# The attention's two-step places put one tile position earlier in a hybrid transformer block

## The chip, the cores and the metric

One core of a Trainium2 chip runs the whole block. The metric is the device time of one execution in microseconds (us), lower is better; the median of three runs is quoted. TensorE is PE in the profile (its weight loads are PEld), VectorE is DVE, ScalarE is ACT, GpSimd is POOL, SyncE (which issues most DMAs) is SP.

## What is computed

For 512 tokens of width 1024 (float32), with d = 1024, 16 query heads and 4 key/value heads of 64:

```
xn = rmsnorm(x);  zu, zv, q, k, va, ga, gb = split(xn @ w_in)
y_a = (gelu(zu) * (W_s @ layernorm(gelu(zv)) + b_s)) @ w_branch_a
att = softmax with sinks(q k^T / 8 - alibi, own and previous 64-chunk) @ va
y_b = att @ w_branch_b
h   = x + (sigmoid(ga) * y_a + sigmoid(gb) * y_b) @ w_out
out = rmsnorm(h + mixture_of_32_experts(rmsnorm(h)))     # top-1 group, top-2 experts
```

The change lies in the part that makes y_a and att. The experts' part, about half of the time, is not touched.

## The kernel before

The program is written out by hand for each engine: five instruction streams that meet at semaphores only, each stream strictly in its own order. There is no planner.

**Weights.** All projections use 34 weight units of 128x2048 float32, loaded by SP into two raw buffers in turn. Each unit is split into a high part (`whi`, one ACT copy, L1325) and a low part (`wlo`, one DVE subtraction, L1667), since a product of full accuracy is made of three matmuls (`three`, L718 to L722). On ACT and DVE alike `start_unit(c)` splits unit c+1. A "tall" tile (`tall_tile`, L790) is 24 matmuls of 512 columns into one PSUM bank: a 128x512 piece of a projection.

**Order of tiles around the change.** First four units (g = 0 to 7, one tile each of zu, tiles 20 to 27): PE makes the tile into bank 0 or 1, then four matmuls of spatial gating into bank 2 (L890, waits for `gate_used` g); ACT applies Gelu (`gate_tile`, L1331, into `gbuf`); DVE adds the gating bias (L1830), multiplies (L1833, which frees bank 2 through `gate_used`) and splits the result (L1835, L1836). Then four units u = 0 to 3 of 4 tiles each: two gate tiles (`act_tile`, tiles 28 + 2u + m, Tanh on ACT) and two branch tiles (number d = 2u + m) that all go into the one bank 2. A branch tile starts with `pe.wait_ge(gate_used, 8 + d)` (L904): DVE must have read the tile before it out of bank 2 with the product at L1851. Branch tile 2u also needs the split of its own unit (`lo_split`), as does gate tile m = 0. Behind unit 3 come the gate and branch tiles of the second branch (GB), whose branch tiles need the finished attention.

**Attention in places.** The attention is 16 steps (two groups of heads by 8 chunks of 64 tokens), worked in between these tiles. After each tile from some g on, all three engines call `attention_slot(s)`, here called place s. On PE an odd place below 17 issues nothing. An even place does two steps at once (L807 to L853): it waits for `scores_read` s (DVE has taken all scores up to step s - 1 out of the `by_side` banks), makes the scores of steps s and s + 1 (32 small matmuls, L822), the values of steps s - 5 and s - 4 (L838), and the transposes of the probabilities of steps s - 3 and s - 2 (L851). Place 17 holds values and transposes of the last steps, place 18 the last values (L838 alone), place 19 nothing. ACT (L1338) at place s copies the transposed probabilities (even s) and takes the exponential of step s: four `Exp` rows, each with a read of its sum. DVE (L1706) at every place s finishes step s - 1 (L1712 to L1715, waits for its exponential), reads the scores of step s (L1725), makes their negated maxima (L1732 to L1735, on which ACT's `Exp` waits), and at even s splits two attention results (L1743, L1744). Gelu and Exp are in different tables of ACT, so each change between them has an ACT_TABLE_LOAD; Exp and Tanh share one.

**Where the places stand before.** g = 5, 6, 7 hold places 0, 1, 2. In unit u, gate tiles are followed by places 3 + 4u and 4 + 4u, branch tiles by places 5 + 4u and 6 + 4u. So the even ("double") places stand after the second gate tile and after the second branch tile; on PE nothing stands between the two branch tiles of a unit, except in unit 3, where that is place 17.

Of the kernel before, what the change touches and what calls it, by code (L numbers as in the profile page):

```python
# [25 lines left out]
def build_block(nc, x, norm_mix_g, w_in, gate_bias, gmlp_ln_g, gmlp_ln_b, gmlp_w_s, gmlp_b_s,  # L26
# [190 lines left out]
    with ctx:  # L217
# [206 lines left out]
        def step_of(n):  # L424
            return n // CHUNKS, n % CHUNKS

        def turned_at(slot):
            steps = (slot - 3, slot - 2) if slot % 2 == 0 and slot <= STEPS else (slot - 2,) if slot == STEPS + 1 else ()
            return [n for n in steps if 0 <= n < STEPS]
# [6 lines left out]
        def group_of(step):  # L436
            return (step + 1) // 2 + 1
# [254 lines left out]
        def _(pe):  # L692
# [109 lines left out]
            def act_tile(c, m, a):  # L802

                pe.wait_ge(act_tile_read, a - 1)
                tall_tile(c, m, bank[a % 2][:, :], xnT_hi, xnT_lo, act_tile_done)
# [65 lines left out]
            for c in range(ZU, GA):  # L871
                for m in range(2):
                    g = 2 * (c - ZU) + m
                    act_tile(c, m, 20 + g)
                    if g == 0:
                        pe.wait_ge(wsT_ready, 1)
                        pe.wait_ge(act_tile_read, 20)
                        for j in range(2):
                            for t in range(TT):
                                mm = pe.transpose(bank[6 + j][:, t * P:(t + 1) * P], vaT[:, j, t * P:(t + 1) * P], ident[:, :])  # L880
                        mm.then_inc(va_psum, 1)
                        for j in range(2):
                            for t in range(TT - 1):
                                mm = pe.transpose(bank[4 + j][:, t * P:(t + 1) * P],
                                                  vaT[:, j, t * P + HD:(t + 1) * P + HD], ident[:, :])
                        mm.then_inc(va_psum, 1)
                    pe.wait_ge(ln_ready, TT)
                    pe.wait_ge(gate_used, g)
                    for b in range(TT):
                        mm = pe.matmul(bank[2][:, b * P:(b + 1) * P], v_tok[:, b, g * P:(g + 1) * P], wsT[:, g, :],  # L890
                                       start=True, stop=True)
                    mm.then_inc(sv_done, 1)
                    if g >= 5:
                        attention_slot(g - 5)

            for u in range(4):
                for m in range(2):
                    act_tile(GA + 2 * u, m, 28 + 2 * u + m)
                    attention_slot(3 + 4 * u + m)
                for m in range(2):  # L900
                    if u == 0 and m == 0:
                        pe.wait_ge(sp_ready, KT)
                    d = 2 * u + m
                    pe.wait_ge(gate_used, 8 + d)  # L904
                    tall_tile(GA + 2 * u + 1, m, bank[2][:, :], spT_hi, spT_lo, dve_tile_done)
                    attention_slot(5 + 4 * u + m)

            for u in range(4):
                for m in range(2):
# [404 lines left out]
        def _(act):  # L1314
# [12 lines left out]
            def start_unit(c):  # L1327
                if c + 1 < UNITS:
                    split_hi(c + 1)
# [8 lines left out]
            def attention_slot(s):  # L1338
                for step in turned_at(s):
                    _, n = step_of(step)  # L1340
                    keys = slice(0, P if n else HD)
                    act.wait_ge(turned, group_of(step))
                    if step >= 2:
                        act.wait_ge(pv_done, group_of(step - 2))
                    act.activation(probsT[step % 2][keys, :, :], bank[5 + step % 2][keys, :].rearrange("k (r q) -> k r q", r=REP),
                                   ACT.Copy).then_inc(probsT_ready, 1)
                if s < STEPS:
                    _, n = step_of(s)
                    act.wait_ge(negmax_ready, s + 1)
                    for r in range(REP):  # L1350
                        row = probs[s % 4][:, r, 0 if n else HD:]
                        act.activation(row, row, ACT.Exp, bias=neg_max[s % 2][:, r:r + 1],  # L1352
                                       accum_out=denom[s % 2][:, r:r + 1])
                    act.activation(sink_e[s % 2], sink_e[s % 2], ACT.Exp).then_inc(exp_done, 1)
# [65 lines left out]
            for c in range(ZU, GA):  # L1420
                if c < GA - 1:
                    start_unit(c)
                for m in range(2):
                    g = 2 * (c - ZU) + m
                    gate_tile(20 + g, ACT.Gelu)
                    if g in (5, 7):
                        start_unit(GA - 1 if g == 5 else GA)
                    if g >= 5:
                        attention_slot(g - 5)

            for u in range(4):
                if u:
                    start_unit(GA + 2 * u)
                for m in range(2):
                    j = 2 * u + m
                    gate_tile(28 + j, ACT.Tanh, bias=gate_b[:, j:j + 1], scale=0.5)
                    attention_slot(3 + 4 * u + m)
                start_unit(GA + 2 * u + 1)
                for m in range(2):
                    attention_slot(5 + 4 * u + m)  # L1440
            for u in range(4):
                start_unit(GB + 2 * u)
                for m in range(2):
# [199 lines left out]
        def _(dve):  # L1643
# [167 lines left out]
            for c in range(ZU, GA):  # L1811
                for m in range(2):
                    g = 2 * (c - ZU) + m
                    if m == (0 if c == GA - 1 else 1):
                        start_unit(c)
                    if g == 0:
                        dve.wait_ge(va_psum, 1)
                        for j in range(2):
                            last = dve.tensor_copy(va_even[:, :, j * P:(j + 1) * P],
                                                   bank[6 + j][:, :].rearrange("p (t c) -> p t c", t=TT))  # L1820
                        last.then_inc(va_ready, 1)
                        dve.wait_ge(va_psum, 2)
                        for j in range(2):
                            last = dve.tensor_copy(va_odd[:, :, j * P:(j + 1) * P],
                                                   bank[4 + j][:, 0:(TT - 1) * P].rearrange("p (t c) -> p t c", t=TT - 1))
                        last.then_inc(va_ready, 1)
                    dve.wait_ge(sv_done, g + 1)
                    dve.wait_ge(act_tile_read, 20 + g + 1)
                    dve.wait_ge(sp_ready, g)
                    then(dve.tensor_tensor(gated[:, :].rearrange("p (b i) -> p b i", b=TT),  # L1830
                                           bank[2][:, :].rearrange("p (b i) -> p b i", b=TT),
                                           gate_bs[:, g:g + 1, :].to_broadcast([P, TT, P]), ALU.add))
                    dve.tensor_tensor(gated[:, :], gbuf[g % 2][:, :], gated[:, :], ALU.mult).then_inc(gate_used, 1)  # L1833
                    dve.wait_ge(gate_used, g + 1)
                    then(dve.tensor_copy(spT_hi[:, g, :], gated[:, :]))  # L1835
                    dve.tensor_tensor(spT_lo[:, g, :], gated[:, :], spT_hi[:, g, :].bitcast(F32),  # L1836
                                      ALU.subtract).then_inc(sp_ready, 1)
                    if g >= 5:
                        attention_slot(g - 5)
            for u in range(4):  # L1840
                if u == 0:
                    start_unit(GA)
                for m in range(2):
                    attention_slot(3 + 4 * u + m)
                    if m == 0 and u:
                        start_unit(GA + 2 * u)
                for m in range(2):
                    d = 2 * u + m
                    dve.wait_ge(dve_tile_done, d + 1)
                    dve.wait_ge(act_tile_read, 28 + d + 1)  # L1850
                    dve.scalar_tensor_tensor(out=branch_a[:, d, :], in0=gbuf[d % 2][:, :], scalar=1.0, in1=bank[2][:, :],  # L1851
                                             op0=ALU.add, op1=ALU.mult).then_inc(gate_used, 1)
                    attention_slot(5 + 4 * u + m)
                    if m == 0:
                        start_unit(GA + 2 * u + 1)
            for u in range(4):
# [455 lines left out]
```

## Time and profile before

| | us |
|---|---|
| median of 3 runs (lowest to highest) | 897.48 (896.48 to 897.56) |
| the profiled execution, whole | 897.09 |
| its span on the core | 895.4 |
| mean granted TensorE clock | 0.979 of full |
| PE busy | 844.7 (94%) |
| DVE busy | 427.2 (48%) |
| ACT busy | 230.3 (26%) |

The 1.7 us between span and execution lie outside what the trace shows. The zu tiles with g = 4 to 7 run from 151.4 to 179.4 us of the span, the four units of gate and branch tiles from there to 292 us. In the timeline each row is start, duration, engine, line, operation, what it writes and reads, how many were merged, and in brackets the idle time of that engine just before and what ended it. Matmuls overlap: one with 512 columns is listed with 0.39 us, but the next starts 0.23 us after it.

### The profile page before, as it was taken

The page shows a single profiled execution, that of the slowest core. Times are in us where ns is not written, and L with a number is a line of the kernel's source. Part 1 is how long each engine was busy: PE and PEld are TensorE (multiplying, and loading weights), DVE is VectorE, ACT ScalarE, POOL GpSimd, SP SyncE. Part 2 cuts the span into 40 slices and gives each one's busy share as a digit, 9 for nine tenths or more (in the row PEclk, how much of TensorE's full clock was granted, in tenths as well). Part 3 has the DMA queues.
Part 4 walks back from the last instruction along what each step waited for, and adds up shares of the span by engine and source line. Part 5 has one row for each costly group of instructions (what it writes and reads, how often), then busy time and mean ns, then how long its engine had stood idle before and what let it go on. Part 6 is the DMA issues. An engine that isn't in the chain of part 4 may idle for free.

```text
span 895.4 us, 11442 instructions
## 1 busy us (share of the span) xinstructions
PE 844.7 (94%) x4635; PEld 550.3 (61%) x4635; DVE 427.2 (48%) x824; ACT 230.3 (26%) x423; POOL 7.6 (1%) x24
## 2 busy tenths in 40 slices
PE   8999999999999999999999969999994799999975
PEld 7888888877777888888834324544531353644632
DVE  5538325677765344436769244135133224335133
ACT  6322222464443222213304111110110100100114
POOL 0000000000000100000000000000000000000000
PEclk9999999999999999999999979999996899999998
DMA  8544312212122743695999999999999999999994
GB/s 298 143 94 111 104 51 94 94 48 95 48 95 49 229 130 94 238 399 232 370 374 372 401 427 430 427 427 427 426 429 429 426 428 427 429 426 427 427 410 184
DMA packets 72407, 250.01 MB, mean 279 GB/s; under 512 B 23032, under 2 KB 46624, under 8 KB 59168
## 3 DMA queue, kind: packets, MB, share of 16 engines
q1 hardware_dynamic: 71984, 248.18, 71.3%
q0 software_dynamic: 288, 1.05, 0.3%
q8 instruction: 38, 0.62, 0.3%
q14 instruction: 17, 0.14, 0.0%
q10 hardware_dynamic: 80, 0.02, 0.0%
HBM read 245.04 MB, written 4.20 MB: 278 GB/s over the span
## 4 chain that ended last, share of the span: by engine, by line
PE 87%; DMA 9%; DVE 2%; ACT 1%; issue 1%; SPq 0%; DVEq 0%; ACTq 0%
PE bank L1045 18%; PE bank L720 10%; PE bank L722 10%; PE bank L721 10%; PE bank L1104 8%; DMA R<-w_down 5%; DMA R<-w_up 3%; PE bank L749 2%; PE bank L748 2%; PE bank L747 2%; PE bank L1132 2%; PE bank L1009 2%; PE by_side L1009 2%; PE bank L1133 2%; PE bank L1091 2%; PE bank L851 1%
## 5 line engine op out<-in xcount | busy, mean ns | idle before, releaser
L1045 PE MATMUL bank<-R,packT 128*64 128x512 f32 (+1 forms) x972 | 184.7, 605 | 14.4 <-DMA R<-w_up 13.3
L1045 PEld LDWEIGHTS bank<-R,packT 128*64 128x64 f32 (+1 forms) x972 | 58.0, 128 | 123.3 <-issue 122.8
L1667 DVE TENSOR_TENSOR wlo<-raw,whi 128x2048 fp32r<-128x2048 f32 x33 | 75.5, 2288 | 84.8 <-ACT whi L1325 84.7
L720 PE MATMUL bank<-xnT_hi,whi 128*128 128x512 f32 x288 | 113.2, 393 | 0.0
L722 PE MATMUL bank<-xnT_hi,wlo 128*128 128x512 f32 x288 | 112.1, 389 | 0.0
L721 PE MATMUL bank<-xnT_lo,whi 128*128 128x512 f32 x288 | 112.1, 389 | 0.0
L1104 PE MATMUL bank<-R,actT 128*64 128x512 f32 (+1 forms) x384 | 76.4, 658 | 13.7 <-DMA R<-w_down 13.5
L1325 ACT ACTIVATE whi<-raw 128x2048 fp32r<-128x2048 f32 x33 | 63.1, 1912 | 68.4 <-PE by_side L722 33.8
L1104 PEld LDWEIGHTS bank<-R,actT 128*64 128x64 f32 (+1 forms) x384 | 23.0, 137 | 62.0 <-issue 61.3
L720 PEld LDWEIGHTS bank<-xnT_hi,whi 128*128 128x128 f32 x288 | 54.1, 188 | 11.3 <-issue 0.6
L722 PEld LDWEIGHTS bank<-xnT_hi,wlo 128*128 128x128 f32 x288 | 54.1, 188 | 11.3
L721 PEld LDWEIGHTS bank<-xnT_lo,whi 128*128 128x128 f32 x288 | 54.1, 188 | 10.9
L2156 DVE SCALAR_TENSOR_TENSOR y_lo<-bank,small,y_hi 128x512 fp32r<-128x512 f32 x26 | 19.3, 750 | 82.1 <-ACT y_hi L1541 82.1
L2165 DVE TENSOR_TENSOR h_tok<-bank,h_tok 128x512 f32<-128x512 f32 x84 | 52.2, 679 | 7.0 <-PE bank L1133 7.0
L1541 ACT ACTIVATE y_hi<-bank,small 128x512 fp32r<-128x512 f32 x26 | 17.8, 688 | 107.4 <-PE bank L1104 92.1
L2148 DVE TENSOR_TENSOR act_rows<-silu_g,bank 128x512 f32<-128x512 f32 x13 | 14.0, 1080 | 61.8 <-PE bank L1045 61.8
L2142 DVE TENSOR_REDUCE small<-bank 128x1 f32<-128x512 f32 x13 | 9.0, 690 | 71.1 <-PE bank L1062 71.1
L1536 ACT ACTIVATE actT<-by_side 128x512 f32<-128x512 f32 x13 | 7.8, 598 | 120.3 <-PE by_side L1069 120.3
L1132 PE MATMUL bank<-y_hi,onehotT 128*128 128x512 f32 x84 | 35.0, 417 | 1.4 <-ACT packT L1522 1.4
L1133 PE MATMUL bank<-y_lo,onehotT 128*128 128x512 f32 x84 | 33.0, 393 | 0.0
L1352 ACT ACTIVATE probs<-probs,small 128x128 f32<-128x128 f32 (+1 forms) x64 | 24.5, 387 | 23.1 <-DVE small L1735 23.1
L1528 ACT ACTIVATE silu_g<-bank 128x512 f32<-128x512 f32 x12 | 7.2, 597 | 83.5 <-PE bank L1045 83.5
(416 smaller groups left out, 1324.9 us busy)
## 6 DMA issues: line engine op xcount, KB each, us to landing
R<-w_up SPq DMA_DIRECT2D x27, 2048.0 KB, 20.8
R<-w_gate SPq DMA_DIRECT2D x25, 2048.0 KB, 20.8
R<-w_down SPq DMA_DIRECT2D x21, 2048.0 KB, 21.5
raw<-w_in SPq DMA_DIRECT2D x17, 1024.0 KB, 5.1
R<-w_down SPq DMA_DIRECT2D x12, 1024.0 KB, 14.3
R<-w_gate SPq DMA_DIRECT2D x14, 512.0 KB, 7.6
raw<-w_in SPq DMA_DIRECT2D x20, 256.0 KB, 4.6
R<-w_up SPq DMA_DIRECT2D x5, 1024.0 KB, 9.2
```

What stands on the lines that cost most here:

```text
L720: pe.matmul(dst, hi_w, hi_x, start=start, stop=False)
L721: pe.matmul(dst, hi_w, lo_x, start=False, stop=False)
L722: return pe.matmul(dst, lo_w, hi_x, start=False, stop=stop)
L1009: mm = pe.matmul(bank[PACK_BANKS[c // 2]][:, (c % 2) * 2 * P:(c % 2 + 1) * 2 * P], part[:, t, c, :], onehot[:, t, :], start=(t == 0 and pa ...
L1045: mm = pe.matmul(dst[s * w:(s + 1) * w, :], packT[:, side, c, s * w:(s + 1) * w], part_of(s, c) if part_of else slots[s // 2].tiles[s % 2] ...
L1104: mm = pe.matmul(bank[5 + n][s * w:(s + 1) * w, :], actT[:, c, s * w:(s + 1) * w], slots[s // 2].tiles[s % 2][:, c * D + n * 512:c * D + ( ...
L1132: pe.matmul(dst, onehotT[odd][:, t * P:(t + 1) * P], y_hi[:, n * 512:(n + 1) * 512], start=True, stop=False)
L1133: pe.matmul(dst, onehotT[odd][:, t * P:(t + 1) * P], y_lo[:, n * 512:(n + 1) * 512], start=False, stop=True).then_inc(line.spread_done, 1)
L1325: act.activation(whi[c % 2][:, :], raw[c % 2][:, :], ACT.Copy).then_inc(hi_split, 1)
L1352: act.activation(row, row, ACT.Exp, bias=neg_max[s % 2][:, r:r + 1], accum_out=denom[s % 2][:, r:r + 1])
L1667: dve.tensor_tensor(wlo[c % 2][:, :], raw[c % 2][:, :], whi[c % 2][:, :].bitcast(F32), ALU.subtract).then_inc(lo_split, 1)
L2165: dve.tensor_tensor(part, bank[spread_banks(line, i)[n][t]][:, :], part, ALU.add).then_inc(line.h_added, 1)
```

## The change

Every place is put one tile earlier. Place 0 stands at g = 4, places 1 to 3 at g = 5 to 7; gate tiles of unit u are followed by places 4 + 4u and 5 + 4u, branch tiles by 6 + 4u and 7 + 4u. The double places thus stand after the first gate tile and after the first branch tile. The place of the split calls (`start_unit`) in each stream, the tiles and all arithmetic stay as they are. The edit is the same in the three streams; after the last branch tile stands place 19, which is empty on every engine.

```diff
 # tensor (L893), scalar (L1428) and vector (L1838), behind each zu tile g
-                    if g >= 5:
-                        attention_slot(g - 5)
+                    if g >= 4:
+                        attention_slot(g - 4)
...
 # tensor (L896 to L906)
             for u in range(4):
                 for m in range(2):
                     act_tile(GA + 2 * u, m, 28 + 2 * u + m)
-                    attention_slot(3 + 4 * u + m)
+                    attention_slot(4 + 4 * u + m)
                 for m in range(2):
                     if u == 0 and m == 0:
                         pe.wait_ge(sp_ready, KT)
                     d = 2 * u + m
                     pe.wait_ge(gate_used, 8 + d)
                     tall_tile(GA + 2 * u + 1, m, bank[2][:, :], spT_hi, spT_lo, dve_tile_done)
-                    attention_slot(5 + 4 * u + m)
+                    attention_slot(6 + 4 * u + m)
...
 # scalar (L1431 to L1440) and vector (L1840 to L1855): the same two lines
-                    attention_slot(3 + 4 * u + m)
+                    attention_slot(4 + 4 * u + m)
...
-                    attention_slot(5 + 4 * u + m)
+                    attention_slot(6 + 4 * u + m)
```

## Rows read from the trace of the kernel before

**Rows 1.** The page: the chain that ended last, by engine.
```profile
PE 87%; DMA 9%; DVE 2%; ACT 1%; issue 1%; SPq 0%; DVEq 0%; ACTq 0%
```

**Rows 2.** TensorE's waits over the whole span: total, times, longest.
```profile
PE bank L720 <- DVE branch_a L1851: 2.3, 3, 0.8
```

**Rows 3.** The four units: length, busy PE, PEld, DVE, ACT, POOL; clock, DMA.
```profile
182.00:293.00 111.00, 108.66 (x694) 84.56 (x694) 75.61 (x166) 53.00 (x160) 0.00 (x0) 1.00 0.24 73
```

**Rows 4.** Timeline of PE, branch tiles 4 and 5, then place 14, tile 34.
```profile
256.20 0.39 PE L722 MATMUL bank<-spT_hi,wlo 128*128 128x512 f32 x1
257.37 0.50 PE L720 MATMUL bank<-spT_hi,whi 128*128 128x512 f32 x1 [0.78 <-DVE branch_a L1851]
257.71 0.40 PE L721 MATMUL bank<-spT_lo,whi 128*128 128x512 f32 x1
...
265.93 0.48 PE L720 MATMUL bank<-xnT_hi,whi 128*128 128x512 f32 x1
```

**Rows 5.** Timeline of PE, branch tile 6, places 17 and 18 (unit 3).
```profile
284.53 0.65 PE L838 MATMUL bank<-probsT,va_even 128*64 128x256 f32 x4
...
291.28 0.39 PE L722 MATMUL bank<-spT_hi,wlo 128*128 128x512 f32 x1
...
292.18 0.50 PE L720 MATMUL bank<-xnT_hi,whi 128*128 128x512 f32 x1
```

**Rows 6.** Timeline of PE, tile 28 begins, then place 4 behind tile 29.
```profile
179.44 0.48 PE L720 MATMUL bank<-xnT_hi,whi 128*128 128x512 f32 x1
...
190.53 1.10 PE L822 MATMUL by_side<-kT,qT 64*64 64x128 f32 x32
```

**Rows 7.** Timeline of DVE, from g = 5 to place 3.
```profile
160.57 2.29 DVE L1667 TENSOR_TENSOR wlo<-raw,whi 128x2048 fp32r<-128x2048 f32 x1
...
166.91 0.42 DVE L1725 SCALAR_TENSOR_TENSOR probs<-by_side,alibi 128x256 f32<-128x256 f32 x1
...
171.94 0.69 DVE L1830 TENSOR_TENSOR gated<-bank,gate_bs 128x512 f32<-128x512 f32 x1 [1.36 <-PE bank L890]
...
174.87 0.43 DVE L1715 TENSOR_TENSOR probs<-probs,small 128x256 f32<-128x256 f32 x1
...
180.99 0.69 DVE L1830 TENSOR_TENSOR gated<-bank,gate_bs 128x512 f32<-128x512 f32 x1 [3.78 <-ACT gbuf L1336]
...
184.53 0.68 DVE L1725 SCALAR_TENSOR_TENSOR probs<-by_side,alibi 128x512 f32<-128x512 f32 x1
...
189.66 0.68 DVE L1725 SCALAR_TENSOR_TENSOR probs<-by_side,alibi 128x512 f32<-128x512 f32 x1
```

**Rows 8.** Timeline of ACT: Exp of place 0, table load, Gelu (g = 6).
```profile
168.41 0.35 ACT L1352 ACTIVATE probs<-probs,small 128x64 f32<-128x64 f32 x1 [1.22 <-DVE small L1735]
...
169.96 1.28 ACT L1336 ACT_TABLE_LOAD   x1
171.26 0.60 ACT L1336 ACTIVATE gbuf<-bank 128x512 f32<-128x512 f32 x1
```

**Rows 9.** Timeline of DVE: product of branch tile 5, last value (place 14).
```profile
263.14 0.69 DVE L1851 SCALAR_TENSOR_TENSOR branch_a<-gbuf,bank 128x512 f32<-128x512 f32 x1 [0.69 <-PE bank L722]
...
267.92 0.42 DVE L1744 TENSOR_TENSOR attT_lo<-bank,attT_hi 128x256 fp32r<-128x256 f32 x1
```

**Rows 10.** Short stretches around two idle stretches, columns as in rows 3.
```profile
520.00:521.00 1.00, 0.00 (x0) 0.00 (x0) 1.00 (x2) 0.00 (x0) 0.00 (x0) 0.74 0.98 410
...
530.00:531.00 1.00, 1.00 (x12) 0.28 (x8) 0.00 (x0) 0.00 (x0) 0.00 (x0) 0.64 1.00 426
...
850.00:855.00 5.00, 3.46 (x16) 2.50 (x14) 4.63 (x8) 2.41 (x4) 0.00 (x0) 1.00 1.03 439
```

**Rows 11.** Timeline of PE: the two idle stretches in brackets.
```profile
498.57 7.07 PE L1045 MATMUL bank<-R,packT 128*32 128x512 f32 x64 [0.34 <-ACT packT L1518]
...
525.21 9.78 PE L1104 MATMUL bank<-R,actT 128*32 128x512 f32 x64 [7.64 <-DMA R<-w_down]
...
855.30 1.13 PE L1139 MATMUL bank<-h_tok,ident 128*128 128x512 f32 x2 [1.84 <-DVE h_tok L2165]
```

More of the change, by code:

```diff
@@ L1427, in _ @@
                         start_unit(GA - 1 if g == 5 else GA)
-                    if g >= 5:
-                        attention_slot(g - 5)
+                    if g >= 4:
+                        attention_slot(g - 4)
             for u in range(4):
@@ L1837, in _ @@
                                       ALU.subtract).then_inc(sp_ready, 1)
-                    if g >= 5:
-                        attention_slot(g - 5)
+                    if g >= 4:
+                        attention_slot(g - 4)
             for u in range(4):
@@ L1843, in _ @@
                 for m in range(2):
-                    attention_slot(3 + 4 * u + m)
+                    attention_slot(4 + 4 * u + m)
                     if m == 0 and u:
@@ L1852, in _ @@
                                              op0=ALU.add, op1=ALU.mult).then_inc(gate_used, 1)
-                    attention_slot(5 + 4 * u + m)
+                    attention_slot(6 + 4 * u + m)
                     if m == 0:
```

## The prediction

> **What bounds the kernel now.** I read the chain that ended last first: 87% of the span is PE [rows 1], so an edit counts by what it does to PE's idle time; a shorter DVE or ACT is worth nothing in itself. Then the window of the four units: 108.66 of 111.00 us are PE busy, at full granted clock [rows 3]. So at most 2.34 us can be won there without taking matmuls away, as the profile counts idle time. The waits of PE name one releaser inside that window: the product at L1851, 2.3 us in three waits [rows 2]. The timeline shows what one of them is. Branch tile 4 issues its last matmul at 256.20, branch tile 5 its first at 257.37, because both use bank 2 and DVE has to read it in between [rows 4]. Inside tiles a matmul follows the other after 0.23 us (two tiles and the step to place 4, from 179.44 to 190.53, are 11.09 us for 48 matmuls [rows 6]). In unit 3, where place 17 stands between the two branch tiles, PE goes on with it and shows no wait [rows 5]. What follows the four units hangs on PE's progress as well (later weight loads wait for tiles), so I let a shift at 292 us pass to the end one for one.
>
> **Part 1, the three seams of units 0 to 2.** The double place comes between product and next tile. From DVE's product to PE's next tile it is 2.79 us where a double place lies between (263.14 to 265.93) [rows 9, 4], so the product of 0.69 us is wholly hidden. The seam costs now 1.17 us from last to first matmul, and the one after it 0.34 (257.37 to 257.71) [rows 4], against 0.23 each: 0.94 + 0.11 = 1.05 us. Three of them: **-3.15 us**. The place itself costs PE what it cost before: the same matmuls, and as many changes between tile and place. Bounds: -2.3 (the profile's idle time alone [rows 2]) to -3.5 (three times the full 1.17). I take the gap between rows, as it counts the restart too.
>
> **Part 2, the seam of unit 3.** Place 17 moves ahead, behind tile 35, and place 18 takes its seat. It is short: from the last matmul of the tile before (291.28) to the first behind it (292.18) it is 0.90 us [rows 5], while DVE's product needs 1.17 [rows 4]. So a wait of 0.27 us comes here: **+0.3 us**, between 0 and 0.6.
>
> **Part 3, the start.** This is where the change may pay back what it wins. Even places do two steps, and PE's place 4 waits until DVE has taken the scores of step 3. Today it is just in time: DVE's read begins at 189.66, lasts 0.68 and ends at 190.34; PE starts at 190.53 [rows 7, 6]. Both sides now move.
>
> PE's side: the places 0 and 2 come before tile 28 in either order and place 3 gives PE nothing, so tile 28 begins at 179.44 again [rows 6]. Place 4 now follows after one tile. Half of 11.09 us later is 185.0 [rows 6], so PE asks 5.5 us sooner than today.
>
> DVE's side: place 0 stands at g = 4, so DVE begins it when the results of g = 4 are split, at 160.57, where the weight split of 2.29 us starts today [rows 7]. What follows is a chain through two engines. From the first score read of place 0 to ACT's Exp is 1.50 us (166.91 to 168.41), and from there to the next Gelu 2.85 (to 171.26), of which the table load is 1.28 [rows 7, 8]. The Gelu has to wait for this Exp, since ACT works in order, and DVE's gated addition waits for the Gelu, 0.68 later (171.94) [rows 7]. Done from 160.57 on: Exp at 162.07, Gelu of g = 5 at 164.92, gated addition of g = 5 at 165.60. The next round is today's from g = 6 to g = 7: 171.94 to 180.99, 9.05 us [rows 7], while PE has a tile about every 7 us, so PE's pace does not hold it. It gives g = 6 at 174.65. The round after that is longer by 0.26: DVE normalises 128x512 instead of the 128x256 of the first step (0.69 against 0.43 [rows 9, 7]; both are one DVE pass over such a tile). It gives g = 7 at 183.96. From the gated addition to the next score read are 3.54 us (180.99 to 184.53), and the read takes 0.68 [rows 7]: the scores of step 3 are taken at 188.18. PE can begin 0.1 to 0.2 us later (today 190.34 to 190.53), so at 188.3. The weight splits of DVE that stand at g = 5 and g = 6 (2.29 us each) fall into the time when DVE waits for the Gelu, as the 3.78 us of idle at 180.99 shows [rows 7]; they are free. The round trip thus is late by 188.3 - 185.0: **+3.3 us** of idle PE, once. Bounds: three rounds with some 0.5 us of error each, 1.8 to 4.8.
>
> The row shows the Gelu 0.02 us behind the end of its table load (169.96 + 1.28 to 171.26) [rows 8]. The Trainium skill (ScalarE: Activation LUTs, section What ACT_TABLE_LOAD costs) gives a drain of some 1.38 us beside the load of 1.28 for each change of table. By the page, the first change would make Part 3 an estimated 4.7 instead of 3.3; the trace has no such drain here, and the sum goes by the row.
>
> **Part 4, the rest of the streams.** Behind the first branch tile DVE now has the product, the double place and then the weight split for the next gate tile. Today the same product and double place stand behind the second branch tile: from 263.14 to 268.34 (267.92 + 0.42) [rows 9], 5.2 us. With the split of 2.29 [rows 7] it is 7.5 us, so ready 270.6 in the time of these rows. PE would want it after place and tile, at 265.93 [rows 4] + 5.5 = 271.4. The margin is 0.8 us in each unit, and it costs nothing while it holds. If it is gone, PE waits by what is missing. ACT has Tanh in the table of Exp, so its later places add no load. SP's loads wait for the splits; they move by a few us, against a full tile or more of slack, and the DMAs use 24% of their time in this window [rows 3]. POOL waits for the end of the attention, which comes sooner; what it then does is needed far later. PE's fixed work is unchanged.
>
> **Sum.** -3.15 + 0.3 + 3.3 = +0.45 us. The profiled execution took 897.09 (span 895.4), so it becomes 897.5; the median of the runs shown is 0.39 above it, so **897.9 us** for the median. That is no change: about 0.2% (1.8 us) is what a measurement of this kernel can tell from nothing. Own range from the bounds: 895.6 to 900.0, with the ends of all terms rarely together, so 896.2 to 899.4.
>
> **Rivals.** (a) The clock falls in the one long stall, and the kernel is slower. After 7.64 us of idle, from 517.57 to 525.21, the granted clock went from full to half level (1.2 GHz) inside the microsecond 520 to 521 (mean 0.74), so about 2.9 us after the last matmul, and came back at 530 to 531, over 5 us after the restart [rows 10, 11]. An idle of 1.84 us kept the clock (1.00 in its stretch) [rows 10, 11]. My stall of 3.3 us lies just beyond the one value and not far above the other. Price: the 64 matmuls after the long idle took 9.78 us, 64 alike at full clock 7.07 [rows 11], so 2.7 us, giving 900.6; by this one fall it decides from a stall of about 2.9 us on, perhaps not in each execution. For it: my number is above 2.9. Against it: it is one place only, and the bounds reach down to 1.8. The Trainium skill (TensorE: Matmul & The Clock Gate, section HAM oscillation — how this bites in real kernels) has the rule that idle gaps of the engine throttle it again; by that rule this case would be as here. Chance 0.22. (b) The seams are hidden and the start costs next to nothing, because DVE and ACT catch up in their idle times ahead of place 4: -3.15 + 0.3 = -2.9, giving 894.6. For it: DVE is idle for 3.78 us at g = 7; against it: that idle is the chain itself. Chance 0.09. (c) The margin of 0.8 us in Part 4 is gone by a further 0.5 to 1 us in each of three units: + 1.5 to 3 on top, about 900. Chance 0.06. (d) The change does not do what it says, that is, PE waits for the product behind the double place as well, since DVE comes late to it: +3.15, giving 901.0. Place 17 in unit 3 speaks against it [rows 5]. Chance 0.02.
>
> **Chances.** Forecast 0.61, (a) 0.22, (b) 0.09, (c) 0.06, (d) 0.02. Faster by over 0.2% needs below 895.7: (b), and nearly nothing of the forecast, 0.09. Slower needs above 899.3: most of (a), some of (c), (d) and the upper edge of the forecast, 0.26. Within 0.2%: 0.65. The range reaches from 895.8, where most of (b) is left out, to 901.0, which takes in (a) and (c).
>
> **What would show it.** In the profile after: no wait of PE on L1851 in units 0 to 2, and one of about 0.3 us ahead of branch tile 7; an idle PE of about 3.3 us ahead of L822 at some 185 us, released by DVE's L1725; one more pair of table loads on ACT; gated additions at about 165.6, 174.7 and 184.0; the granted clock at 1.00 behind the stall. It is wrong if this stall is under 1.5 us, if the clock falls behind it, or if PE waits for `wlo` ahead of gate tiles 30, 32 or 34.

## The result, and the profile after

The changed kernel took 900.12 us (median of 10 executions, 898.80 to 900.79) against 897.14 us of the kernel before on the same chip (10, 896.03 to 898.97): a ratio of 1.0031, 95% interval 1.0022 to 1.0041. It is slower by 2.8 us by that ratio, by 3.0 between the medians. I had forecast 897.9 and "no change"; the time lies inside the range, on the side of the first rival.

The profiled execution of the changed kernel took 899.53 us, with a span of 897.5. Its waits of PE over the whole span, of which these two belong to the changed stretch, answer to [rows 2]:

```profile
PE by_side L822 <- DVE probs L1725: 3.1, 1, 3.1
...
PE bank L720 <- DVE branch_a L1851: 0.2, 1, 0.2
```

The three waits on the product at L1851 are gone, 2.3 us in all; one of 0.2 us is left, and a new one of 3.1 us stands ahead of the scores. The seam of branch tiles 4 and 5, in the timeline of PE, for [rows 4]:

```profile
259.95 0.39 PE L722 MATMUL bank<-spT_hi,wlo 128*128 128x512 f32 x1
260.27 1.10 PE L822 MATMUL by_side<-kT,qT 64*64 64x128 f32 x32
261.31 0.65 PE L838 MATMUL bank<-probsT,va_even 128*64 128x256 f32 x4
261.79 0.60 PE L838 MATMUL bank<-probsT,va_odd 128*64 128x256 f32 x4
262.32 1.09 PE L851 MATMUL bank<-ident,probs 128*128 128x128 f32 x8
263.17 0.48 PE L720 MATMUL bank<-spT_hi,whi 128*128 128x512 f32 x1
```

Read it as: tile 4 ends, the double place fills PE without a bracket, tile 5 starts with no wait. The seam of branch tiles 6 and 7, where only the short place 18 stands, for [rows 5]:

```profile
288.52 0.39 PE L722 MATMUL bank<-spT_hi,wlo 128*128 128x512 f32 x1
288.84 0.65 PE L838 MATMUL bank<-probsT,va_even 128*64 128x256 f32 x4
289.69 0.50 PE L720 MATMUL bank<-spT_hi,whi 128*128 128x512 f32 x1 [0.20 <-DVE branch_a L1851]
```

From 288.52 to 289.69 is 1.17 us, against 0.90 around place 18 before. The start, in the timeline of PE around place 4, for [rows 6]:

```profile
184.56 0.39 PE L722 MATMUL bank<-xnT_hi,wlo 128*128 128x512 f32 x1
188.02 1.99 PE L822 MATMUL by_side<-kT,qT 64*64 64x128 f32 x32 [3.07 <-DVE probs L1725]
189.78 1.06 PE L838 MATMUL bank<-probsT,va_even 64*64 64x256 f32 x4
190.78 1.97 PE L851 MATMUL bank<-ident,probs 128*128 128x128 f32 x8
192.40 0.77 PE L720 MATMUL bank<-xnT_hi,whi 128*128 128x512 f32 x1
```

Two things are to be seen. PE waits for DVE's read of the scores of step 3. And what comes behind the wait is slow: 32 small matmuls are listed with 1.99 us, the same with 1.10 before. Short stretches of the same execution (length; busy PE, PEld, DVE, ACT, POOL; granted clock; DMA share and GB/s) give the reason, for [rows 10]:

```profile
184.00:186.00 2.00, 0.95 (x5) 0.45 (x3) 1.90 (x4) 1.98 (x2) 0.00 (x0) 1.00 0.01 4
186.00:188.00 2.00, 0.00 (x0) 0.00 (x0) 1.90 (x5) 0.76 (x1) 0.00 (x0) 0.85 0.00 0
188.00:190.00 2.00, 1.98 (x34) 1.98 (x36) 1.90 (x5) 0.68 (x3) 0.00 (x0) 0.50 0.03 8
190.00:192.00 2.00, 2.00 (x12) 1.24 (x9) 1.93 (x4) 1.64 (x8) 0.00 (x0) 0.50 0.00 0
192.00:194.00 2.00, 2.00 (x8) 1.71 (x7) 1.93 (x4) 1.09 (x2) 0.00 (x0) 0.50 0.63 188
194.00:196.00 2.00, 2.00 (x10) 1.59 (x9) 1.11 (x5) 1.54 (x8) 0.00 (x0) 0.94 0.98 332
```

The clock fell to its half level (1.2 GHz) inside 186 to 188, while the engine stood still, and was back at 2.4 GHz only after 194. Before, the whole stretch ran at 1.00 [rows 3]. The chain that made PE wait is visible on DVE, whose timeline answers to [rows 7]:

```profile
165.39 0.69 DVE L1830 TENSOR_TENSOR gated<-bank,gate_bs 128x512 f32<-128x512 f32 x1 [1.37 <-PE bank L890]
...
174.43 0.69 DVE L1830 TENSOR_TENSOR gated<-bank,gate_bs 128x512 f32<-128x512 f32 x1 [1.57 <-issue]
...
183.75 0.69 DVE L1830 TENSOR_TENSOR gated<-bank,gate_bs 128x512 f32<-128x512 f32 x1 [3.78 <-ACT gbuf L1336]
...
187.28 0.68 DVE L1725 SCALAR_TENSOR_TENSOR probs<-by_side,alibi 128x512 f32<-128x512 f32 x1
```

The two round trips take 9.04 and 9.32 us; the scores of step 3 are read at 187.96, and PE starts 0.06 us later.

**One measure for what follows.** Profiles differ by a few tenths of a us before the changed stretch even begins, so I take the distance from the spatial gating of g = 4 (first row of L890 behind 156 us) to the first transpose of h (first row that reads `h_tok`, at some 420 us). It holds the changed stretch, and nothing that the DMAs of the experts' part can disturb. Before it is 420.17 - 156.95 = 263.22 us, after it is 423.11 - 156.74 = 266.37: 3.15 us more. Below I call it the front distance.

### The profile page after: what moved, and what is told of

Same layout as the page of the kernel before. It is cut to its first block, busy times and chain, and to the rows that moved or that the text cites. A ratio compares the mean times of both kernels' runs of the same rounds, so it can differ in the third digit from the quotient of the medians.

```text
span 897.5 us, 11444 instructions
## 1 busy us (share of the span) xinstructions
PE 847.2 (94%) x4635; PEld 553.8 (62%) x4635; DVE 426.9 (48%) x824; ACT 232.9 (26%) x425; POOL 7.0 (1%) x24
## 4 chain that ended last, share of the span: by engine, by line
PE 83%; DMA 11%; DVE 3%; ACT 1%; issue 1%; SPq 0%; DVEq 0%; POOL 0%; ACTq 0%; POOLq 0%
PE bank L1045 17%; PE bank L720 9%; PE bank L721 9%; PE bank L722 9%; DMA R<-w_down 8%; PE bank L1104 8%; DMA R<-w_gate 3%; PE bank L747 2%; PE bank L748 2%; PE bank L749 2%; PE bank L1009 2%; PE by_side L1009 2%; PE bank L1132 2%; PE bank L1091 2%; PE bank L1133 1%; PE bank L851 1%
```

## The experiments

Theory 1: the change itself costs PE next to nothing, since the wait at the start pays for the seams; what makes it slow is that the idle engine loses its clock. Theory 2: the fall of the clock in this profile was chance, and the waits alone are the loss.

**e0_after: the changed kernel again**, on the chip of e3_start_only, e2_later and e1_fill. No edit.

> The changed kernel again, on the chip of the other three. Both theories: about 0.3% (2.8 us) slower than before. Theory 1 (stall and clock): PE idle for some 3.1 us ahead of place 4, and the clock at half level for 5 to 7 us behind it. Theory 2 (stall alone, the clock's fall in the first profile was chance): the same stall, the clock at 1.00 in this stretch in a good part of the profiles, and the time still 2.8 us longer.

Measured: 899.76 us (10 executions, 897.95 to 901.80) against 897.74 (25), ratio 1.0028 (1.0017 to 1.0039). Its profiled execution is the fastest of the ten. Timeline of PE, then short stretches, columns as above:

```profile
184.41 0.39 PE L722 MATMUL bank<-xnT_hi,wlo 128*128 128x512 f32 x1
187.87 1.10 PE L822 MATMUL by_side<-kT,qT 64*64 64x128 f32 x32 [3.08 <-DVE probs L1725]
188.80 0.60 PE L838 MATMUL bank<-probsT,va_even 64*64 64x256 f32 x4
189.33 1.09 PE L851 MATMUL bank<-ident,probs 128*128 128x128 f32 x8
190.18 0.48 PE L720 MATMUL bank<-xnT_hi,whi 128*128 128x512 f32 x1
```

```profile
186.00:188.00 2.00, 0.13 (x4) 0.13 (x8) 1.90 (x6) 0.61 (x1) 0.00 (x0) 1.00 0.00 0
188.00:190.00 2.00, 2.00 (x42) 1.61 (x43) 1.90 (x5) 0.83 (x5) 0.00 (x0) 1.00 0.04 8
```

The wait is the same, 3.08 us, but here the clock stays. The place takes 2.31 us (187.87 to 190.18) where it took 4.38 in the first profile (188.02 to 192.40). The front distance is 420.00 - 156.59 = 263.41, only 0.19 us above before. So this stretch of the changed kernel is as long as that of the kernel before when the clock holds. That a fall comes in some executions and not in others fits neither theory's first wording wholly: it is part of the loss, and not in each execution.

**look1 to look4: four more profiles of the changed kernel**, to see how often the clock falls and what time goes with it. No edit. They ran on a further chip, where one execution of the kernel before took 897.39 us.

> The changed kernel once more, one profiled execution, to see whether its clock falls behind the wait of place 4. Two profiles so far: one fell at 187.6 (899.53 us), one kept it (897.95). Theory 1: an execution whose clock falls there takes 899.4 or more, one that keeps it 898.9 or less. Theory 2: no relation.

> As look1, another execution of the changed kernel: with a fall of the clock near 187 us 899.4 or more, without it 898.9 or less (theory 1).

> As look1, another execution of the changed kernel: with a fall of the clock near 187 us 899.4 or more, without it 898.9 or less (theory 1).

> As look1, another execution of the changed kernel: with a fall of the clock near 187 us 899.4 or more, without it 898.9 or less (theory 1).

| profile | clock at half level, from (us of the span) | front distance | against before | execution, us |
|---|---|---|---|---|
| e0_after | none in this stretch | 263.41 | +0.19 | 897.95 |
| look3 | 189.0, for 3.4 us | 264.99 | +1.77 | 898.56 |
| look1 | 189.4, for 3.4 us | 265.02 | +1.80 | 900.57 |
| first profile | 187.4, for 6.8 us | 266.37 | +3.15 | 899.53 |
| look4 | 187.3, for 6.8 us | 266.34 | +3.12 | 900.12 |
| look2 | 187.9, for 6.8 us | 266.42 | +3.20 | 900.56 |

In five of six the clock fell. The front distance comes in three sizes, by how long the clock stayed low, and not by the wait, which is 3.07 to 3.09 us in each. From 157 us on to the transposes, no other stretch of these profiles is below full level. In the three with 6.8 us the fall came inside the wait, 2.4 to 2.7 us after PE had become idle. In look1 and look3 it came after the restart. PE's timeline of look1 shows it: the first rows are at full speed, the transposes behind them not.

```profile
188.05 1.10 PE L822 MATMUL by_side<-kT,qT 64*64 64x128 f32 x32 [3.09 <-DVE probs L1725]
188.97 0.62 PE L838 MATMUL bank<-probsT,va_even 64*64 64x256 f32 x4
189.53 1.97 PE L851 MATMUL bank<-ident,probs 128*128 128x128 f32 x8
```

The whole time follows the front distance only roughly: look3 fell and took 898.56, under the 899.4 that I had set. The experts' part behind 420 us varies from one execution to the next as well, by some 2 us (span less the start of the transposes is 474.4 in the first profile and 476.9 in look1), with falls of the clock of its own. My two limits were too sharp for single executions.

The clock of whole executions says the same about more than six of them. The mean granted clock is 0.9771 on average over the ten executions of e0_after, and 0.9766 over the ten of the first measurement, against 0.9798 over the 25 of the kernel before on the chip of e0_after. A deficit of 0.0027 to 0.0032 of some 898 us is an estimated 5 to 6 us at half level per execution, between the 3.4 and the 6.8 us of the table.

**e3_start_only: the early start alone.** Against the changed kernel, on all three engines:

```diff
                 for m in range(2):
                     act_tile(GA + 2 * u, m, 28 + 2 * u + m)
-                    attention_slot(4 + 4 * u + m)
+                    if u or m:
+                        attention_slot(3 + 4 * u + m)
...
-                    attention_slot(6 + 4 * u + m)
+                    attention_slot(5 + 4 * u + m)
```

> Only the early start: places 0 to 3 at g = 4 to 7 as in the change, nothing behind tile 28, place 4 behind tile 29 and all later places as before. If the stall comes from PE asking one tile sooner, there is no wait ahead of place 4 (scores of step 3 are read by 188.2, asked at 190.5), the clock stays and the time is that of before within 1 us. Rival (the early chain of Exp, table load and Gelu itself delays PE): some wait of PE between 160 and 190 us and over 1 us slower than before.

Measured: 897.25 us (11 executions) against 897.74 (25), ratio 1.0002 (0.9993 to 1.0011). Between 100 and 440 us PE has only the old waits:

```profile
PE bank L720 <- DVE branch_a L1854: 2.3, 3, 0.8
```

The front distance is 420.27 - 157.05 = 263.22, that of before to the hundredth, and the mean granted clock of the 11 executions is 0.9797, that of before. Four places with Gelu between them, and the additional pair of table loads, cost nothing as long as PE asks for place 4 behind tile 29. The stall needs both halves of the change: the chain, and PE asking one tile sooner.

**e2_later: the seams without the start.** Against the kernel before the places go one tile later:

```diff
-                    if g >= 5:
-                        attention_slot(g - 5)
+                    if g >= 6:
+                        attention_slot(g - 6)
...
-                    attention_slot(3 + 4 * u + m)
+                    attention_slot(2 + 4 * u + m)
...
-                    attention_slot(5 + 4 * u + m)
+                    attention_slot(4 + 4 * u + m)
...
 # tensor
                     act_tile(GB + 2 * u, m, 36 + 2 * u + m)
+                    if u == m == 0:
+                        attention_slot(18)
...
 # vector
                 start_unit(GB + 2 * u)
+                if u == 0:
+                    attention_slot(18)
                 start_unit(GB + 2 * u + 1)
```

> The places moved by one tile in the other direction from before (place 0 at g = 6, double places again behind the first tile of each pair, place 18 behind the first gate tile of the second branch). If the seams are worth 3.15 us and the loss is in the start alone: PE waits neither on L1851 nor ahead of place 4, the clock stays, and the time is 3 us under before (894). Rival (the seams' gain is not real, or is given back later): within 1 us of before.

Measured: 894.51 us (6 executions, 894.41 to 894.72) against 897.74 (25), ratio 0.9966 (0.9953 to 0.9979), 3 us faster than before. The four units in one row, for [rows 3]:

```profile
182.00:293.00 111.00, 111.00 (x736) 87.83 (x735) 76.97 (x167) 53.54 (x167) 0.00 (x0) 1.00 0.25 77
```

PE is busy for 111.00 of 111.00 us, at full clock. The front distance is 417.17 - 157.18 = 259.99, 3.23 us less than before. This is the price of the three seams, with nothing else of PE's changed but the seats of the places; ACT has one pair of table loads fewer, and PE waits for none. This version beats both kernels.

**e1_fill, e5_fill3, e6_fill1: the engine kept busy while it waits.** The changed kernel with n products of 512 columns that nothing reads, n = 6, 3 and 1. The first ran on the chip of e0_after, the other two on another, each beside the kernel before on its own chip:

```diff
                     else:
+                        if s == 4:
+                            for _ in range(n):
+                                pe.matmul(bank[6][:, :], ident[:, :], kT[:, 0, :], start=True, stop=True)
                         pe.wait_ge(scores_read, s)
```

> The changed kernel with 6 products of 512 columns (about 0.43 us each, 2.6 us) that nothing reads, ahead of PE's wait in place 4, so that the engine is busy while it waits. Theory 1: the start of place 4 stays where it is (188.0), the clock stays at 1.00, and the time falls by the price of the half clock, about 2.5 us, to within 1 us of before. Theory 2: the time stays 2.8 us above before, as the waiting itself is unchanged.

e1_fill measured 900.24 us (8 executions) against 897.74 (25), ratio 1.0026 (1.0016 to 1.0037). It did not come down, which taken alone speaks for theory 2. The timeline of PE shows that my filling was too long:

```profile
184.79 5.31 PE L815 MATMUL bank<-kT,ident 128*128 128x512 f32 x12
190.03 1.10 PE L825 MATMUL by_side<-kT,qT 64*64 64x128 f32 x32
```

Each product became two instructions that start 0.43 us apart, so six took 5.3 us and pushed place 4 from 188.0 to 190.03. The clock stayed at 1.00 (184 to 196, one row: PE 12.00 of 12.00 busy), and the front distance is 422.15 - 156.74 = 265.41: +2.19, of which 2.0 are the filling that overran. The mean granted clock of its eight executions is 0.9801, that of before (0.9798). The run exchanged one loss for the other, and tells nothing between the theories by its time.

> The changed kernel with 3 instead of 6 unread products ahead of PE's wait in place 4: 6 of them took 5.31 us in the trace of e1_fill and pushed place 4 to 190.0, so 3 take 2.7 and end before it. Theory 1 (the idle engine loses its clock in many executions): place 4 begins at 188.0, the clock stays at 1.00 until 430, and the median is 0.5 to 1 us above before, 898.2. Theory 2 (the whole loss is the wait): 899.8 as for the changed kernel.

e5_fill3 measured 898.00 us (12 executions, 896.86 to 899.27) against 897.18 (23), ratio 1.0007 (0.9999 to 1.0016). Timeline of PE, then its stretch:

```profile
184.72 2.73 PE L815 MATMUL bank<-kT,ident 128*128 128x512 f32 x6
187.96 1.10 PE L825 MATMUL by_side<-kT,qT 64*64 64x128 f32 x32 [0.51 <-DVE probs L1728]
```

```profile
184.00:196.00 12.00, 11.49 (x79) 8.19 (x78) 10.61 (x23) 7.58 (x23) 0.00 (x0) 1.00 0.27 89
```

Place 4 starts when it did, since DVE reads the scores no sooner, and still the time is only 0.8 us above before, where the changed kernel was 2.0 (e0_after) and 3.0 us above (first measurement). The mean granted clock of the twelve executions is 0.9798. The filling does no useful work; all it does is to keep the engine running. The front distance is 420.09 - 156.67 = 263.42. Theory 2 falls: the place where PE goes on is the same, and the loss is not.

> The same with one product (0.9 us), so that 2.2 us of idle are left instead of 3.1. Theory 1 with the fall setting in only after nearly 3 us: as e5_fill3, near 898.2, and no value above 900. If 2.2 us are enough for a fall in some executions: in between, near 899. Theory 2: 899.8.

e6_fill1 measured 898.26 us (12 executions, 897.29 to 901.40) against 897.18 (23), ratio 1.0015 (1.0005 to 1.0026); its profile has 2.23 us of idle, the clock at full level and a front distance of 420.11 - 156.69 = 263.42. Ten of twelve lie where e5_fill3 lies, two are above 900 (900.45 and 901.40), against my expectation that none would be. Their traces were not taken. Their mean granted clocks are 0.975 and 0.977, those of the other ten 0.977 to 0.981, and the one execution above 900 of the kernel before (900.05) has 0.982. That points to a fall of the clock in these two, but it does not show where it fell.

**e4_tanh: the chain without its table loads.** Tanh replaces Gelu for half of the gates, which changes u and all that follows from it; only the stretch to 200 us is read.

```diff
-                    gate_tile(20 + g, ACT.Gelu)
+                    gate_tile(20 + g, ACT.Gelu if g < 4 else ACT.Tanh)
```

> The changed kernel with Tanh in place of Gelu for the gates g = 4 to 7, so that ACT needs no table change between Exp and the gates there. This changes the values of u in the gated branch and so all that follows, the choice of experts too; only the stretch to 200 us is read. If the start is late by the chain Exp, table load, gate, DVE: 3 loads of 1.28 us leave the chain, 3.8 us, and PE's wait of 3.1 us ahead of place 4 is gone. Rival (DVE has too much to do by itself in this stretch): the wait stays over 2 us.

One execution. The timeline of PE shows no wait ahead of place 4:

```profile
184.46 0.39 PE L722 MATMUL bank<-xnT_hi,wlo 128*128 128x512 f32 x1
184.91 1.10 PE L822 MATMUL by_side<-kT,qT 64*64 64x128 f32 x32
```

and that of DVE shows the scores of step 3 read 3.11 us sooner than in the changed kernel (187.28 there):

```profile
184.17 0.68 DVE L1725 SCALAR_TENSOR_TENSOR probs<-by_side,alibi 128x512 f32<-128x512 f32 x1
```

The step from 184.46 to 184.91 is 0.45 us instead of 0.32, so the read (ended 184.85) is only just in time. DVE has the same work as in the changed kernel, and a Tanh takes 0.57 to 0.60 us where a Gelu takes 0.60; the lateness comes from the table change between Exp and Gelu in the chain.

## Why the prediction was right or wrong

**What bounds it.** Right. PE's path decided each run, by its idle time and, which the prediction's sum left out, by its clock; shifts at 290 us went through to the end, within the 2 us by which the experts' part varies.

**Part 1, the seams: -3.15.** Right. No wait is left in units 0 to 2, and e2_later, which has this gain without the wait at the start, has a front distance shorter by 3.23 us.

**Part 2, the last seam: +0.3.** Right: 1.17 us instead of 0.90, so 0.27.

**Part 3, the start: +3.3.** Right in mechanism and nearly in size: from 184.56 to 188.02 is 3.46 us instead of 0.32, so +3.14. The gated additions came at 165.39, 174.43 and 183.75, forecast 165.60, 174.65 and 183.96: all 0.2 us sooner, as was the start of this profile's stretch (156.74 instead of 156.95). e3_start_only and e4_tanh show the two conditions: PE asks one tile sooner, and the Gelu waits behind the table load. The page of the Trainium skill on ScalarE's activation tables (ScalarE: Activation LUTs, section What ACT_TABLE_LOAD costs) gives a drain of 1.38 us beside each load; the trace has ACT's last instruction end 0.02 us ahead of the load (163.39 to 163.41) and the Gelu 0.01 us behind the load's end (163.41 + 1.28 to 164.70), so the measurement decides, and the drain stays out.

```profile
163.20 0.19 ACT L1354 ACTIVATE small<-small 128x4 f32<-128x4 f32 x1
163.41 1.28 ACT L1336 ACT_TABLE_LOAD   x1
164.70 0.60 ACT L1336 ACTIVATE gbuf<-bank 128x512 f32<-128x512 f32 x1
```

**Part 4.** Right: no wait on a weight split came. In unit 2 DVE ends the split at 267.78 (265.50 + 2.28), and PE begins tile 34 at 268.73: a margin of 0.95 us, forecast 0.8.

**The sum.** By these rows it is -3.15 + 0.27 + 3.14 = +0.26 us, and where the clock held, the front distance measured +0.19 to +0.20 (e0_after, e5_fill3, e6_fill1). The forecast for this case was +0.45. One sum of the prediction is off: by its own bounds (-3.5 + 0 + 1.8 and -2.3 + 0.6 + 4.8, on 897.48) the range is 895.8 to 900.6, not 895.6 to 900.0. The range that it gave in the end, 895.8 to 901.0, holds both.

**The step that failed is the choice between the cases.** The sum has no term for a fall of the clock. I gave 0.61 to the case in which the clock holds in the wait and 0.22 to rival (a), in which it falls. The clock fell in five of six profiles, and the prediction had named a fall behind the stall as a sign that it is wrong. The median of the executions is near that of the rival: 900.12 measured, 900.6 forecast for (a). That 900.12 lies within the range is owed to the range, which took in this rival, and not to the mechanism of the forecast. The argument for (a) was right to look at the one fall of the trace before (inside 520 to 521, with the last matmul at 517.18 and idle from 517.57, so after some 2.9 us). With a forecast wait of 3.3 us it should have led to a chance near or above one half. The 2.9 us were no border either: in three profiles the clock fell after 2.4 to 2.7 us. What I had called its counterargument, that it is one place only, concerns the price and not the chance. The price was forecast at 2.7 us; the profiles show 1.6 (3.4 us at half level) and 2.9 to 3.0 (6.8 us), as differences of front distances to e0_after. The Trainium skill (TensorE: Matmul & The Clock Gate, section HAM oscillation — how this bites in real kernels) has idle gaps of the engine throttle it again. The trace agrees in kind, with a fall in five of six profiles at a gap of 3.07 to 3.09 us; the sixth had the same gap and kept its clock, so by these profiles it is no rule for each execution.

## What to carry to other kernels

Work that is moved between two tiles to hide a wait has to be ready there: follow its inputs back through every engine in order, round by round, since a place moved one tile earlier asks for a chain (here Exp, table change, Gelu, DVE) that keeps its own pace. Here the same parity could be had in the other direction, one tile later, which won 3 us where the change lost 2 to 3. And count a stall of some 3 us on TensorE as the stall plus a likely fall of the clock, here 1.6 to 3.0 us more in five of six profiles: moving the waiting into one place was dearer than three seams of about 1 us with the same sum.

## What the runs showed of the hardware

- The same program with the same wait of 3.07 to 3.09 us kept the clock in one profile and lost it in five, in two of them only 1.1 and 1.4 us after the engine had started again (189.0 and 189.4, restart at 187.90 and 188.05). The low level lasted 3.4 us in two and 6.8 us in three.
- Three unread products of 0.9 us each during the wait kept the clock at full level in the profile taken, and the median was 0.8 us above before instead of 2.0 to 3.0. What sets in which execution the clock falls was not settled.
